# The set-up of a mixer reordered: weight splits, filters, u rows and broadcast rows change places

### What does this kernel compute?

```python
mod = (c @ w_ada + b_ada)[:, None, :]
sh_m, sc_m, gt_m, sh_f, sc_f, gt_f = jnp.split(mod, 6, axis=-1)
h = rms_norm(x, g_pre_mix) * (1.0 + sc_m) + sh_m
z = h @ w_in
u, f, q, k, v = jnp.split(z, splits, axis=-1)          # 384, 256, 384, 128, 128 columns
y_ssm = s5_mixer(u, lam_re, lam_im, log_dt, b_re, ...)  # state space, 24 groups, both directions
y_fft = fourier_mixer(f, w_fft)                         # FFT over positions and head columns
y_att = window_attention(q, k, v, sink)                 # banded, blocks of 128
y = jnp.concatenate([y_ssm, y_fft, y_att], axis=-1) @ w_out
x = x + gt_m * rms_norm(y, g_post_mix)
# later: h = rms_norm(x, g_pre_ffn) * (1 + sc_f) + sh_f; x = x + gt_f * rms_norm(ffn(h), g_post_ffn)
```

### What was edited?

Five things change place. VectorE splits units 8 and 9 between the weighings of blocks 4 to 6, and folds the Fourier input ahead of the filters' taps. TensorE makes the filters behind unit 7 in place of unit 6, and the column sums and turned states of units 7 to 9 stand at other steps; at step 2 of unit 8 TensorE waits for the taps (k_ready). ScalarE copies u rows in place of VectorE, once the first table is done (mod_ready 4). The first table gets larger temporary tiles. The broadcast rows are spread, multiplied and scaled at the end of the attention.

```diff
 def mix_tensor(pe, t):
+        def spread_row(i):
+            pe.wait_ge(c_spread, 3 + i)
...
+            for k in range(KD):
+                ins = t.matmul(row_banks(i)[:, P * k:P * (k + 1)], row_cols[i][:, k, :], ident[:], start=True, stop=True)
+            ins.then_inc(k_mm, 1)
...
+        pe.wait_ge(mod_ready, 3)
         for i in range(2):
             scores(i)
         for q in range(3):
             states(0, q)
-        pe.wait_ge(mod_ready, 4)
+        pe.wait_ge(win_ready, 12)
...
+            if i in ROWS_AT:                       # ITEMS + 3, ITEMS + 5
+                spread_row(ROWS_AT.index(i))
+
+        pe.wait_ge(mod_ready, 6)
...
 def mix_scalar(act, steps):
+        act.wait_ge(mod_ready, 4)
+        for i in range(6):
+            b, sq = i // 2, i % 2
+            act.wait_ge(u_turned, i + 1)
+            s.copy(u_rows[:, 8 * b:8 * b + 8, 4 * sq:4 * sq + 4, :].rearrange("p g s c -> p s g c"),
+                   bank(6 + i % 2).rearrange("p (s g c) -> p s g c", s=4, g=8)).then_inc(u_rows_ready, 1)
...
 def turns(v, steps, d):
-            step = max(x for x in (3, 4, 6, PAIRS) if x * w <= (3 if d else 2) * NCH)
+            step = max(x for x in (3, 4, 6, PAIRS) if x * w <= 3 * NCH)
...
 def mix_vector(dve, v, steps):
-        for i in range(6):
-            b, sq = i // 2, i % 2
-            dve.wait_ge(u_turned, i + 1)
-            v.tensor_copy(u_rows[...], bank(6 + i % 2)...).then_inc(u_rows_ready, 1)
...
                 states_part(n, k)
+        spread_rows()
         sums(NT - 1)
+        for i in range(2):
+            scale_row(i)
...
 sync, load_block
-                if b == 5 and k == 4:
+                if b == 7 and k == 4:
                     sp.wait_ge(k_ready, 1)
                     sp.dma_start(k_shift[7 * GC:8 * GC, :], k_sum[0:GC, 1, :]).then_inc(k_shift_in, 16)
...
 vector
         split(7)
         weigh_block(4)
+        split(8)
+        weigh_block(5)
+        split(9)
+        weigh_block(6)
+        fold_fourier(dve, v, steps)
         square(pw[:, 0, 1], pw[:, 1, 1], col(12), col(10))
         square(pw[:, 0, 2], pw[:, 1, 2], pw[:, 0, 1], pw[:, 1, 1])
         square(pw[:, 0, 0], pw[:, 1, 0], pw[:, 0, 2], pw[:, 1, 2])
-        for m in range(6):
-            square(pw[:, 0, m + 1], pw[:, 1, m + 1], pw[:, 0, m], pw[:, 1, m])
 
         dve.wait_ge(k_mm, 1)
...
+        steps.add(v.tensor_copy(k_sum[:, 0, :], bank(0, taps)))
+        steps.settle()
         dve.sem_inc(k_ready, 1)
-        split(8)
-        weigh_block(5)
+        weigh_block(7)
         dve.wait_ge(k_shift_in, K_SHIFT_0 + 16)
-        v.tensor_tensor(k_sum[:, 0, :], bank(0, taps), k_shift[:], ALU.add).then_inc(k_ready, 1)
-        weigh_block(6)
-        weigh_block(7)
+        v.tensor_tensor(k_sum[:, 0, :], k_sum[:, 0, :], k_shift[:], ALU.add).then_inc(k_ready, 1)
         steps.add(v.memset(fw_rows[:], 0.0))
         steps.settle()
         dve.sem_inc(fw_zero, 1)
-        split(9)
-        dve.wait_ge(ada_mm, N_ADA)
-        fold_fourier(dve, v, steps)
+        for m in range(6):
+            square(pw[:, 0, m + 1], pw[:, 1, m + 1], pw[:, 0, m], pw[:, 1, m])
         late_modulations()
...
-        turns(v, steps, 0, scale_rows)
+        turns(v, steps, 0)
+        dve.sem_inc(mod_ready, 1)
+        dve.wait_ge(win_mm, Z_ALL)
         mix_vector(dve, v, steps)
...
 tensor
+        SUMS_AT = ((7, 5), (8, 2), (8, 6), (9, 6))
...
-                elif n == 8 and k in (0, 2, 6):
-                    if k == 0:
-                        pe.wait_ge(k_ready, 2)
-                    sum_block(4 + (k + 2) // 4)
-                elif n == 9 and k == 0:
-                    sum_block(7)
-                if n == 7 and k >= 4:
-                    turn_state(k - 4)
-                elif n == 8:
-                    turn_state(k + 4)
+                elif (n, k) in SUMS_AT:
+                    if n == 8:
+                        pe.wait_ge(k_ready, 1)
+                    sum_block(4 + SUMS_AT.index((n, k)))
+                if n >= 8 and k >= 2:
+                    turn_state(6 * (n - 8) + k - 2)
                 ins = unit_step(n, k)
             ins.then_inc(win_mm, 1)
-            if n == 6:
+            if n == 7:
                 filters()
-        for i in range(2):
-            spread_row(i)
         mix_tensor(pe, t)
```

More of the change, by code:

```diff
@@ L117, in body @@
     ada_acc = [place(f"ada_acc{i}", [P, HALF], RR + (8 + 2 * i) * KB) for i in range(2)]
-    mod_sum = place("mod_sum", [P, 4, KD], RR + 39 * KB)
-    row_cols = [place(f"row_cols{i}", [P, KD, P], RR + 4 * KB * i) for i in range(2)]
+    row_cols = [place(f"row_cols{i}", [P, KD, P], GR + 4 * KB * i) for i in range(2)]
     c_bcast = place("c_bcast", [P, KD, P], RR + 40 * KB)
@@ L198, in body @@
     yf_odd = place("yf_odd", [P, 2, HALF], XR + 28 * KB)
-    f_diff = place("f_diff", [P, HALF], RR + 10 * KB)
+    f_diff = place("f_diff", [P, HALF], RR + 16 * KB)
     u_rows = place("u_rows", [P, GROUPS, CH, GC], RR)
@@ L217, in body @@
     probs = [place(f"probs{i}", [P, SPAN], at) for i, at in enumerate(probs_at)]
-    turn_tmp = [[place(f"turn_tmp{d}_{i}", [P, n], at + 4 * n * i) for i in range(4)]
-                for d, (n, at) in enumerate(((2 * NCH, RR + 8 * KB), (3 * NCH, XR + 20 * KB)))]
+    turn_tmp = [[place(f"turn_tmp{d}_{i}", [P, 3 * NCH], at + 12 * NCH * i) for i in range(4)] for d, at in enumerate((RR, XR + 20 * KB))]
     probs_t = [place(f"probs_t{i}", [P, SPAN], RR + 40 * KB + 1536 * i) for i in range(2)]
@@ L276, in mix_sync, with row_banks @@
         blocks_sync(sp)
+    ROWS_AT = (ITEMS + 3, ITEMS + 5)
+    def row_banks(i):
+        return psum[:, 5 * i * HALF:5 * i * HALF + D]
     def mix_tensor(pe, t):
+        def spread_row(i):
+            pe.wait_ge(c_spread, 3 + i)
+            if i == 0:
+                pe.wait_ge(scores_used, ITEMS)
+            else:
+                pe.wait_ge(states_used, NT)
+            for k in range(KD):
+                ins = t.matmul(row_banks(i)[:, P * k:P * (k + 1)], row_cols[i][:, k, :], ident[:], start=True, stop=True)
+            ins.then_inc(k_mm, 1)
         pe.wait_ge(fw_in, 16 * 5)
@@ L556, in mix_scalar, with turns @@
         blocks_scalar(act, steps)
-    def turns(v, steps, d, between=None):
+    def turns(v, steps, d):
         tr, ti = turn[d][:, 0], turn[d][:, 1]
@@ L564, in turns @@
         for m in range(NCH.bit_length() - 1):
-            if m == 6 and between:
-                between()
             w = 1 << m
@@ L597, in mix_vector @@
     def mix_vector(dve, v, steps):
-        for i in range(6):
-            b, sq = i // 2, i % 2
-            dve.wait_ge(u_turned, i + 1)
-            v.tensor_copy(u_rows[:, 8 * b:8 * b + 8, 4 * sq:4 * sq + 4, :].rearrange("p g s c -> p s g c"),
-                          bank(6 + i % 2).rearrange("p (s g c) -> p s g c", s=4, g=8)).then_inc(u_rows_ready, 1)
         def states_part(c, part):
@@ L678, in sums, with spread_rows, scale_row @@
             v.reciprocal(att_sum[:, of_block(n)], att_sum[:, of_block(n)]).then_inc(sums_ready, 1)
+        def spread_rows():
+            steps.settle()
+            for i, part in enumerate((2, 5)):
+                v.tensor_copy(row_cols[i][:], bias_cols[:, part, :].unsqueeze(2).to_broadcast([P, KD, P])).then_inc(c_spread, 1)
+        def scale_row(i):
+            row = (row_a, row_b)[i]
+            dve.wait_ge(k_mm, i + 2)
+            steps.add(v.tensor_tensor(row[:], row[:], row_banks(i), ALU.mult))
+            steps.settle()
+            dve.sem_inc(mod_ready, 1)
         turns(v, steps, 1)
+        dve.wait_ge(bc_in, 16 * 3)
+        dve.wait_ge(fm_mm, 5)
         steps.add(v.tensor_scalar(by_head(sink_neg[:]), sink_row[:].rearrange("p (e j) -> p j e", e=2), -1.0, None, ALU.mult))
@@ L3802, in _ @@
                 store(n - 2)
[L3803 to L3806, removed]
+        for i in range(12):
             turned_state(i)
@@ L4029, in late_modulations @@
             dve.wait_ge(ada_mm, N_ADA)
[L4030 to L4044, removed]
+            late = bias_cols[:, 2:6].rearrange("p a k -> p (a k)")
+            steps.add(v.tensor_tensor(late, bank(0, 4 * KD, 384), late, ALU.add))
             steps.settle()
             dve.sem_inc(mod_ready, 1)
+            steps.add(v.tensor_copy(mod_cols[:, 2, :], bias_cols[:, 3, :]))
+            steps.add(v.scalar_tensor_tensor(mod_cols[:, 3, :], bias_cols[:, 4, :], 1.0, norm_cols[:, 1, :], ALU.add, ALU.mult))
+            steps.settle()
         def lam_b_at(k):
@@ L4140, in _ @@
         dve.sem_inc(fw_zero, 1)
-        split(9)
-        dve.wait_ge(ada_mm, N_ADA)
-        fold_fourier(dve, v, steps)
+        for m in range(6):
+            square(pw[:, 0, m + 1], pw[:, 1, m + 1], pw[:, 0, m], pw[:, 1, m])
         late_modulations()
-        def scale_rows():
-            for i in range(2):
-                scale_row(i)
         dve.wait_ge(carry_ready, 2)
-        turns(v, steps, 0, scale_rows)
+        turns(v, steps, 0)
+        dve.sem_inc(mod_ready, 1)
```

(1 more changed line is left out.)

### What did one profiled run look like?

The page is one execution under the profiler, slowest core; times in us unless marked ns, Lnnn a source line. Parts: engine busy times, 40 slices in busy tenths (PEclk is TensorE's granted clock), DMA queues, the critical chain, the costliest instruction groups (busy, mean ns, idle before and its releaser), DMA issues.

```text
span 2914.4 us, 37420 instructions
## 1 busy us (share of the span) xinstructions
PE 2812.8 (97%) x13573; PEld 2252.5 (77%) x13573; DVE 2102.5 (72%) x3839; ACT 1331.9 (46%) x2340; POOL 197.5 (7%) x250
## 2 busy tenths in 40 slices
PE   7998998999999999999999999999999999999997
PEld 3885677788888888888888887786677888888886
DVE  7888727988898568766666667798737866665568
ACT  3113746544444454433333453577744433333443
POOL 2050000000000000000000000223610000000000
PEclk9988999999999999999999999999999999999999
DMA  7542034244445884344447753111023354455864
GB/s 235 152 148 43 9 130 130 83 166 166 162 150 189 278 264 148 130 154 153 151 159 282 252 189 116 50 44 34 1 100 125 130 163 155 151 164 200 299 195 145
DMA packets 345430, 436.84 MB, mean 150 GB/s; under 512 B 29701, under 2 KB 191533, under 8 KB 345070
## 3 DMA queue, kind: packets, MB, share of 16 engines
q1 hardware_dynamic: 342290, 428.46, 45.1%
q10 hardware_dynamic: 2956, 5.99, 0.6%
HBM read 317.59 MB, written 116.50 MB: 149 GB/s over the span
## 4 chain that ended last, share of the span: by engine, by line
PE 72%; DVE 7%; ACT 2%; POOL 1%; issue 1%; DMA 0%; DVEq 0%; SPq 0%; ACTq 0%
PE psum L1993 39%; PE psum L1444 21%; PE psum L2956 4%; PE psum L1984 3%; PE psum L1084 2%; DVE count_junk L3487 1%; PE psum L3159 1%; PE psum L3146 1%; PE psum L3172 1%; PE psum L3036 0%; ACT sign_junk L3253 0%; DVE x_t L1690 0%; DVE x_b L2463 0%; POOL p_wide L3654 0%; DVE x_lo L2536 0%
## 5 line engine op out<-in xcount | busy, mean ns | idle before, releaser
L1444 PE MATMUL psum<-far_op,far_op 128*128 128x512 f32 x2772 | 629.5, 389 | 0.0
L1444 PEld LDWEIGHTS psum<-far_op,far_op 128*128 128x128 f32 x2772 | 520.1, 188 | 108.1 <-issue 0.2
L1993 PE MATMUL psum<-x_b,w_near 128*128 128x512 f32 x1440 | 346.0, 389 | 0.8 <-DVE w_near L1616 0.8
L1993 PE MATMUL psum<-x_t,w_near 128*128 128x512 f32 x1440 | 336.4, 389 | 1.7 <-ACT psum L1730 1.7
L1993 PE MATMUL psum<-x_t,w_far 128*128 128x512 f32 x1440 | 336.3, 389 | 0.0
L1993 PEld LDWEIGHTS psum<-x_t,w_near 128*128 128x128 f32 x1440 | 270.2, 188 | 58.2 <-ACT psum L1730 2.1
L1993 PEld LDWEIGHTS psum<-x_b,w_near 128*128 128x128 f32 x1440 | 270.2, 188 | 57.3 <-issue 1.2
L1993 PEld LDWEIGHTS psum<-x_t,w_far 128*128 128x128 f32 x1440 | 270.2, 188 | 56.3 <-ACT u_keep L1742 0.3
L1208 ACT CAST far_op<-far_a 128x512 fp32r<-128x512 f32 x231 | 143.9, 623 | 316.0 <-PE psum L1444 307.8
L1215 DVE TENSOR_TENSOR far_op<-far_a,far_op 128x512 fp32r<-128x512 f32 x231 | 159.7, 692 | 176.7 <-ACT far_op L1208 175.1
L1993 PE MATMUL psum<-x_b,w_far 128*128 128x512 f32 x720 | 173.1, 389 | 1.7 <-DVE val_row L1862 1.7
(11 more groups left out here) (534 smaller groups left out, 4826.7 us busy)
## 6 DMA issues: line engine op xcount, KB each, us to landing
far_a<-row_ops SPq DMA_DIRECT2D x231, 256.0 KB, 2.9
row_ops<-hidden SPq DMA_DIRECT2D x99, 512.0 KB, 5.2
raw<-in_ffn_w SPq DMA_DIRECT2D x88, 512.0 KB, 4.4
col_sums<-hidden SPq DMA_DIRECT2D x66, 512.0 KB, 5.6
far_b<-col_sums SPq DMA_DIRECT2D x132, 256.0 KB, 3.6
raw<-in_w_up SPq DMA_DIRECT2D x44, 512.0 KB, 3.8
hidden<-in_ffn_w SPq DMA_DIRECT2D x44, 512.0 KB, 5.1
far_b<-in_ffn_w SPq DMA_DIRECT2D x66, 256.0 KB, 3.3
```

Source lines behind the costliest of these rows:

```text
L1444: ins = t.matmul(bank(b + n), l[slot][:, rows], r[slot][:], start=(fresh and i == 0 and m == 0), stop=(i == FH - 1 and m == 2), skip_group ...
L1993: ins = t.matmul(bank(b), at[:, l, cols], x[:, k, r], start=(start and k == 0 and m == 0), stop=(k == 3 and m == 2), skip_group_check=not ...
```

### What were the times without the change?

| | us |
|---|---|
| median of 3 runs | 2917.26 |
| the profiled execution, its span | 2914.4 |
| TensorE busy in the span | 2812.8 |
| VectorE busy in the span | 2102.5 |
| ScalarE busy in the span | 1331.9 |

### What happened to the run time?

The kernel needs nearly the same time, 0.28% more.

The changed kernel takes 2926.24 us (median of 5 runs, 2923.02 to 2928.70) against 2916.95 us before (median of 5 runs, 2914.74 to 2917.44). The ratio is 1.0028, with a 95% interval of 1.0017 to 1.0039 (the quotient of the two medians is 1.0032): slower by 8 to 9 us.

The account below looks back on a forecast made before the run. The prediction took TensorE to bound the kernel through the ten weight units, then a TensorE and VectorE chain; -4 (table) + 5 (taps wait) + 1 (broadcast matmuls) = +2 us gave 2919 us, range 2912 to 2926.

Parts of the forecast that it names:

- the chain runs over the first table and the u rows: After the ten weight units, TensorE and VectorE set the pace: first table from 205.6 us, u copies releasing TensorE at 225.4 us.
- the taps would be ready: At unit 8's third step, VectorE was estimated to have the taps copied at 184 to 187 us.
- wait 3 to 6 us: TensorE, near 181 us at unit 8's third step, was to wait this long for the taps.
- taking two scalings out of the table: In VectorE's first table, dropping two scalings and using fewer, larger steps was to save some 4 us of 20 us.
- the table would start about where it did: With TensorE never stalled, the first table, now waiting for the last column sum deep in unit 9, keeps its start.
- the second table's earlier start: On VectorE, claimed to gain nothing, since VectorE already waits 6.3 us for scores there.
- their end, forecast near 176 us: The filters, moved behind unit 7, were to end where unit 7's work plus their 15 us ends.
- the slow end: Strongest way to a slower kernel: taps 8 us late, low clock following, table ending 8 us later; 2926 us, slower 0.25.
- the price of the wait: At unit 8, TensorE's wait for the taps and the slower moment after it were to add 5 us.
- The second: the broadcast rows: In the attention's tail, where ScalarE was said to set the pace, the broadcast matmuls were to cost about 1 us.

### Why the forecast pointed the right way and was too small

**The main cause.** The change is slower because VectorE copies the filter taps too late. VectorE had two splits, two weighings, the Fourier fold (5 us) and three squares (3.7 us) to do ahead of the taps, and TensorE, which had the filters ready at 176.7 us, waited for the copied taps from about 181 to 185.5 us (4.66 us) and then ran about 7 us of products at the lower granted clock. With only the fold and the squares put behind the taps, the kernel took 2913.98 us against 2919.38 us for the kernel before on the same chip: ratio 0.9982 (0.9973 to 0.9992) in place of 1.0028 (1.0017 to 1.0039). TensorE then had no wait there, and the first table started at 205.85 us in place of 213.63. In a kernel with seven eighths of the broadcast rows left out, on the same chip, the same move brought 2924.61 us down to 2912.74. That one order is the difference between a slower kernel and a faster one. VectorE takes its instructions in their order, so work that nobody needs yet delays work that another engine waits for. Of that order the Trainium skill speaks in "TensorE: Matmul & The Clock Gate" (Architectural detail: the array is 16× 32×32, not 1× 128×128): the queue of VectorE is a strict first-in, first-out queue. The trace agrees: the taps' inputs were there at 176.7 us, and the taps began at 182.98 us, behind the squares.

**What the forecast had right.** It said that the chain runs over the first table and the u rows, that the taps would be ready between 184 and 187 us (185.4 measured), that TensorE would be there near 181 us and wait 3 to 6 us (4.66), that taking two scalings out of the table and building it in larger pieces would save about 4 us (it took 19.1 us before and 15.1 after), that without a stall of TensorE the table would start about where it did (205.85 us with the taps first, 205.61 before), and that the second table's earlier start would gain nothing: VectorE's wait for the scores grew from 6.3 to 10.4 us. The forecast took the filters for 15 us from a row that held 80 of their 96 products (the whole group takes 16.5 us before and 17.5 after); their end, forecast near 176 us, came at 176.7. The forecast was 2919 us, with 2926 us as the slow end; 2926.24 us lies 0.24 us past that end. That the slow end came so close is in part luck. It stood for taps 8 us late and a table that ends 8 us later. Measured, the table started 8.0 us later, but u was freed only 3.9 us later, and the rest came from the broadcast rows (3.67 us) and from code that the change does not touch (about 3 us).

**The first step that was mis-sized: the price of the wait.** The forecast gave 5 us for the wait and the slow moment behind it, against 4 us saved. The wait is 4.66 us, but the slow products behind it cost nearly as much again: the column sum and the first two steps of unit 8 behind it take 8.2 us (185.54 to 193.71), where at the full clock the same work takes 4.5 us (0.81 + 2 x 1.83, from the sum at 197.37 and the steps behind it). That is 3.7 us, and with the wait 8.4 us in place of 5. The two speeds are plain in the pairs of products, 1.05 us against 0.62 us; the granted clock from 185.5 to 193.7 us is 0.53, where 0.5 and 1 are its two levels (1.2 and 2.4 GHz). "TensorE: Matmul & The Clock Gate" in the Trainium skill (Part 1) tells of these two levels, and that how busy the engine has been sets them; this trace agrees behind the wait, in which TensorE stood idle. Behind the filters the level is low too (granted clock 0.51 from 162 to 178 us), although the profile shows no idle time of TensorE in them; there the trace does not bear that out.

The trace of the kernel before had the price. Behind its own wait of 1.87 us at 198.84 us the pairs ran slowly until about 203.7 us:

```profile
201.24 1.05 PE L4302 MATMUL psum<-x_hi,win_lower 128*128 128x512 f32 x2
...
205.10 0.61 PE L4302 MATMUL psum<-x_hi,win_lower 128*128 128x512 f32 x2
```

A column sum and five pairs took 4.88 us there, against 3.22 us at 137.57 us for the same work: 1.7 us on top of a wait of 1.87. The price does not grow with the wait in proportion. Behind waits of 1.87, 3.74, 4.66 and 16.86 us (the kernel before, the one with shorter rows, the changed one, the one with the filters back behind unit 6) the products took 1.7, 2.6, 3.7 and 2.5 us longer than at the full clock.

**The second: the broadcast rows.** The forecast put 1 us for them in the attention's tail, since ScalarE was thought to set the pace there. It does until the last exponentials are done, at 353.1 us before. In the last items TensorE had only 0.29 us of idle time in 8.05 us, so the rows' 3.67 us were added in full: the stretch grew to 11.72 us. With one matmul of eight in each row it was 8.59 us. Where the rows stood before, 3.73 us of TensorE's time cost nothing, by the traces, because TensorE had to wait 2.26 us for the u rows behind them and had the last unit's copy to wait for (2.12 us once the rows were gone). For TensorE, work was moved out of a shadow into the light. For VectorE the same move took the two scalings out of the first table, 2.81 us of the 4 us saved (215.09 to 217.90 us before):

```profile
215.09 1.22 DVE L4044 TENSOR_TENSOR row_a<-row_a,psum 128x1024 f32<-128x1024 f32 x1
...
217.90 0.42 DVE L575 TENSOR_TENSOR turn_tmp<-turn,pw 128x256 f32<-128x256 f32 x1
```

So the move of the rows adds 3.67 us at one end and saves 2.81 at the other; no run put them back alone. Over the whole kernel the gain from the shorter rows is not well measured: 1.2 us between the medians when the taps came first, 2.6 us by the ratios when they did not, both within the spread.

**The sum as measured.** At the first products behind the attention the changed kernel is 7.02 us late in the profiled executions: 3.35 us from the table and the taps, after the savings, and 3.67 us from the rows. The whole difference was 9.3 us by the medians (10.0 us by the profiles).

**What stays open.** 2.4 us of the profiles' difference arise near 2035 to 2062 us, in code that both kernels share, where the granted clock was 0.80 in place of 0.93. From 2010 to 2080 us the granted clock is 0.98 before, with the taps first, with the shorter rows and with both, and 0.93 in the changed kernel and with the filters back behind unit 6. Each is one execution, and the kernel with the shorter rows waits for the taps too (3.74 us). Whether the changed kernel's timing brings it about regularly, or these executions differ by chance, no run here shows.

**What the parts are worth.** The rest of the change does pay: with the taps first it is 5.4 us faster than the kernel before by the medians, the broadcast rows' cost in the tail included. The two profiles place 2.8 us of this up to the first output products (359.03 against 361.83 us), and 2.2 us of the lead arise from the freed u to the turning of v (6.92 us against 9.14), at a granted clock of 1.00 against 0.74; whether it is so in every execution, no run here shows. And the parts hang together: with the filters alone put back behind unit 6 the kernel took 2936.89 us (ratio 1.0057), because the early split of unit 9 waits for the buffer that unit 7 frees, 14.60 us longer on VectorE, and TensorE then waits 16.86 us for the taps.

### What carries over to other kernels?

When work is reordered on an in-order engine, list what other engines wait for and put that first: here 8.9 us of work stood ahead of 2.5 us that TensorE needed, and moving it behind them delayed nothing: the first table started 7.8 us sooner. Before moving work off a stretch, see whether it lay in another engine's shadow there, and whether the new place has idle time; a count of idle time between two instructions (0.29 us in 8.05) answers that better than a share of busy time over a longer stretch. And price a wait of TensorE with the slower products behind it, read from a wait that the trace before already has.

### What did the runs show of the hardware?

The wait for the taps varies between executions of nearly the same code: it was 4.66 us in the changed kernel and 3.74 us with the shorter rows, an edit that lies 170 us later. Most of this goes back to the transfer of unit 9's weights: ScalarE's cast waits for it and began at 163.56 us in the one and at 162.31 us in the other, and VectorE's split, which stands ahead of the taps, began at 164.64 us and at 163.39 us. The granted clock fell between 2010 and 2080 us in all six profiles, in code that was the same in all, but not by the same amount (mean 0.93 or 0.98); between the changed kernel and the one before this is worth 2.4 us. Differences of 2 us between single profiles of this kernel say little.
